# Two transformer blocks on one core: the index key and index weights come from one set of turned products

## The diff under test

The wide slab holds the key once and the weights behind it, so that one set of turned products gives the key on partitions 0 to 63 and the weights on partitions 64 to 71, with tokens along the free axis. VectorE copies the weights out, writes the key to both halves of the partitions, and TensorE turns the weights back by two transposes behind unit 3; VectorE scales them then. The 48 token-by-token products of 8 columns are gone. The list of semaphores of two stages is adapted.

```diff
@@ -222,11 +222,11 @@
         att1 = stage("att1", ATT)
         w_out = stage("w_out", "acc_ready", **slabs(4))
         l0 = stage("l0", LAYER)
-        mlp = stage("mlp", FUSED, **slabs(4 * (DFF1 // 512)))
+        mlp = stage("mlp", "unit_ready crossed evac hid_ready hi_ready ht_ready acc_ready", **slabs(4 * (DFF1 // 512)))
         l1 = stage("l1", LAYER)
         ffa = stage("ffa", FUSED, **slabs(3 * (DFF2 // 256)))
         a_in = stage("a_in", PROJ, **slabs(15))
-        idx = stage("idx", "rel_ready relu_ready rel_used sel_ready")
+        idx = stage("idx", "rel_ready relu_ready rel_used wi_copied wi_turned")
         att2 = stage("att2", ATT)
         a_out = stage("a_out", "acc_ready", **slabs(4))
         ffb = stage("ffb", FUSED, **slabs(3 * (DFF2 // 256)))
@@ -1007,11 +1007,11 @@
                 if u.kind == "wide":
 
                     dve.wait_ge(n2.rb_ready, n2.rows + 1)
-                    nc.vector.tensor_tensor(reg[:, KI:KI + SEQ], mm[:, n % 2, 0:SEQ], rb[:, :], ALU.mult)
-                    for t in range(TT):
-                        ins = nc.vector.tensor_scalar(
-                            st[:, WI + 8 * t:WI + 8 * t + 8], mm[:, n % 2, SEQ + 8 * t:SEQ + 8 * t + 8],
-                            st[:, RSTD + t:RSTD + t + 1], HEADS ** -0.5, ALU.mult, ALU.mult)
+                    nc.vector.tensor_copy(reg[64:64 + HEADS, SEL:SEL + SEQ], mm[64:64 + HEADS, n % 2, 0:SEQ])\
+                      .then_inc(idx.wi_copied, 1)
+                    for half in range(2):
+                        ins = nc.vector.tensor_tensor(reg[64 * half:64 * half + 64, KI:KI + SEQ],
+                                                      mm[0:64, n % 2, 0:SEQ], rb[0:64, :], ALU.mult)
                     ins.then_inc(stg.evac, 1)
                     return
 
@@ -1030,6 +1030,12 @@
                 else:
                     ins = nc.vector.tensor_scalar(to, mm[:, n % 2, :], u.factor, None, ALU.mult)
                 ins.then_inc(stg.evac, 1)
+                if stg is a_in and n == GATE_UNIT + 1:
+                    dve.wait_ge(idx.wi_turned, 1)
+                    for t in range(TT):
+                        step(nc.vector.tensor_scalar(st[:, WI + 8 * t:WI + 8 * t + 8], tp[:, 0, 8 * t:8 * t + 8],
+                                                     st[:, RSTD + t:RSTD + t + 1], HEADS ** -0.5,
+                                                     ALU.mult, ALU.mult))
 
 
             for j in range(2):
@@ -1275,11 +1281,6 @@
                     pe.wait_ge(lo_done, u.m + 1)
                     for k in range(KD):
                         ins = product(mm[:, n % 2, 0:SEQ], wide(u.m, k, 0, P), x_all(k), k == 0, k == KD - 1)
-                    if stg is a_in:
-                        for t in range(TT):
-                            for k in range(KD):
-                                ins = product(mm[:, n % 2, SEQ + 8 * t:SEQ + 8 * t + 8], x_tile(k, t),
-                                              wide(u.m, k, P, 8), k == 0, k == KD - 1)
                     ins.then_inc(slab_used, 1)
 
             def out_part(stg, t, j, half):
@@ -1729,6 +1730,13 @@
             for n, u in enumerate(A_UNITS[:-2]):
                 if n >= 2:
                     project(a_in, n, u)
+                if n == GATE_UNIT + 1:
+                    pe.wait_ge(idx.wi_copied, 1)
+                    for t in range(TT):
+                        ins = nc.tensor.transpose(tp[:, 0, 8 * t:8 * t + 8],
+                                                  reg[64:64 + HEADS, SEL + t * P:SEL + (t + 1) * P],
+                                                  idf[64:64 + HEADS, 64:64 + HEADS])
+                    ins.then_inc(idx.wi_turned, 1)
                 if n in INDEX_AFTER:
                     index_scores(INDEX_AFTER[n])
 
@@ -1822,7 +1830,7 @@
     gate[:, :HEADS] = w_in[:, fout:fout + HEADS]
     qi, ki = 3 * D, 3 * D + HEADS * DI
     key = w_mix[:, ki:ki + DI]
-    index = np.concatenate([key, key, w_mix[:, ki + DI:ki + DI + HEADS]], 1)
+    index = np.concatenate([key, w_mix[:, ki + DI:ki + DI + HEADS]], 1)
 
     def ffn(l, i):
         up, down = a["ffn_w_in_2"][l, i], a["ffn_w_out_2"][l, i]
```

## The program it belongs to

```python
def mixer_a(h, w_in, w_out, rel_table):          # S = 256, D_MODEL = 1024, IDX_HEADS = 8, IDX_DIM = 64
    q, k, v, qi, ki, wi = jnp.split(h @ w_in, A_SPLITS, axis=-1)
    qi = qi.reshape(B_, S, IDX_HEADS, IDX_DIM)
    wi = wi * (IDX_HEADS ** -0.5)
    ...                                          # for each block of 128 queries:
        rel = jax.nn.relu(jnp.einsum('bthd,bsd->bths', qib, ki) * (IDX_DIM ** -0.5))
        score = jnp.einsum('bth,bths->bts', wib, rel)
        score = jnp.where(causal[None], score, -jnp.inf)
        _, idx = lax.top_k(score, top_k)         # 64 keys for each query
    ...                                          # attention over the chosen keys, then out @ w_out
```

## Baseline

| | before |
|---|---|
| median of 3 runs | 1439.56 us |
| the profiled execution's own time | 1439.64 us |
| its span | 1437.9 us |
| TensorE busy (matmuls) | 1397.2 us, 97% |
| VectorE busy | 964.4 us, 67% |
| ScalarE busy | 676.7 us, 47% |
| TensorE in the chain that ended last | 91% |
| VectorE in that chain | 4% |
| ScalarE in that chain | 2% |
| mean DMA rate | 181 GB/s |

### Its profile

One profiled execution on the slowest core, in us unless ns is written; L12 is line 12 of the kernel. 1 busy time (PEld: TensorE's weight loads), 2 busy tenths in 40 slices (PEclk: granted clock), 3 DMA queues, 4 the chain that ended last, 5 costly groups with the idle time before them and its releaser, 6 DMA issues.

```text
span 1437.9 us, 18745 instructions
## 1 busy us (share of the span) xinstructions
PE 1397.2 (97%) x7560; PEld 1199.0 (83%) x7560; DVE 964.4 (67%) x1172; ACT 676.7 (47%) x824; POOL 48.2 (3%) x76
## 2 busy tenths in 40 slices
PE   6999999999999999999999999999999999999997
PEld 5878888888888889887888888888888788888886
DVE  5536666577666666776766668666668777686664
ACT  5432543346444552346544555455553544564542
POOL 1001000011000000002000000000000000000000
PEclk9879999999999999999999999999999999999999
DMA  8512745535555544244545536554384455365540
GB/s 326 207 44 104 291 176 193 203 131 205 211 199 179 200 152 179 84 154 163 224 178 202 204 120 234 195 187 175 122 307 171 157 204 192 138 232 197 204 157 30
DMA packets 37734, 259.93 MB, mean 181 GB/s; under 512 B 4345, under 2 KB 4385, under 8 KB 7697
## 3 DMA queue, kind: packets, MB, share of 16 engines
q1 hardware_dynamic: 34272, 245.38, 46.1%
q0 software_dynamic: 3376, 13.34, 2.7%
HBM read 257.65 MB, written 2.63 MB: 181 GB/s over the span
## 4 chain that ended last, share of the span: by engine, by line
PE 91%; DVE 4%; ACT 2%; issue 1%; DMA 1%; POOL 0%; DVEq 0%; POOLq 0%; SPq 0%; ACTq 0%
PE tp L1364 12%; PE mm L1364 12%; PE acc L1213 10%; PE acc L1215 9%; PE acc L1214 9%; PE tp L1365 6%; PE mm L1365 6%; PE mm L1213 5%; PE mm L1214 5%; PE mm L1215 5%; PE tp L1368 2%; PE mm L1368 2%; ACT whi L486 1%; DVE wlo L735 1%; PE tp L1367 1%
## 5 line engine op out<-in xcount | busy, mean ns | idle before, releaser
L735 DVE TENSOR_TENSOR wlo<-raw,whi 128x2048 fp32r<-128x2048 f32 x232 | 529.1, 2288 | 58.9 <-ACT whi L486 58.6
L486 ACT ACTIVATE whi<-raw 128x2048 fp32r<-128x2048 f32 x232 | 441.9, 1910 | 39.5 <-DMA raw<-slabs_dram 32.1
L1364 PE MATMUL mm<-xt,whi 128*128 128x512 f32 x784 | 281.7, 398 | 1.9 <-DVE xt L808 1.9
L1364 PE MATMUL tp<-xt,whi 128*128 128x512 f32 x784 | 281.0, 397 | 0.0
L1213 PE MATMUL acc<-whi,ht 128*128 128x512 f32 x576 | 228.0, 396 | 2.0 <-DVE ht L848 1.1
L1215 PE MATMUL acc<-whi,ht 128*128 128x512 f32 x576 | 225.1, 391 | 0.0
L1214 PE MATMUL acc<-wlo,ht 128*128 128x512 f32 x576 | 224.9, 391 | 0.0
L1365 PE MATMUL tp<-xt,wlo 128*128 128x256 f32 x784 | 219.9, 281 | 0.0
L1365 PE MATMUL mm<-xt,wlo 128*128 128x256 f32 x784 | 219.9, 281 | 0.0
L1364 PEld LDWEIGHTS mm<-xt,whi 128*128 128x128 f32 x784 | 147.5, 188 | 34.6 <-DVE xt L808 2.3
L1364 PEld LDWEIGHTS tp<-xt,whi 128*128 128x128 f32 x784 | 147.5, 188 | 32.1
(11 more groups left out here) (191 smaller groups left out, 1810.0 us busy)
## 6 DMA issues: line engine op xcount, KB each, us to landing
raw<-slabs_dram SPq DMA_DIRECT2D x232, 1024.0 KB, 4.9
vec<-vectors_dram POOLq DMA_DIRECT2D x12, 512.0 KB, 5.9
tables_dram<-table_dram POOLq DMA_DIRECT2D x1, 1536.0 KB, 10.2
hlf<-x_turned_dram SPq DMA_DIRECT2D x2, 512.0 KB, 6.8
h<-x_dram POOLq DMA_DIRECT2D x2, 512.0 KB, 4.4
htf<-tables_dram POOLq DMA_DIRECT2D x1, 1024.0 KB, 6.3
htf<-vectors_dram POOLq DMA_DIRECT2D x1, 1024.0 KB, 9.0
h<-bands_dram POOLq DMA_DIRECT2D x1, 768.0 KB, 9.0
```

The source lines that it names most:

```text
L486: nc.scalar.activation(whi[:, m % RING, :], raw[:, m % RAW, :], ACT.Copy).then_inc(hi_done, 1)
L735: nc.vector.tensor_tensor(wlo[:, m % RING, :], raw[:, m % RAW, :], whi[:, m % RING, :], ALU.subtract).then_inc(lo_done, 1)
L1364: nc.tensor.matmul(both, w[0], xt[:, :, k, :], start=k == 0, stop=False)
```

## Timing with the edit

Change in run time: -0.36%.

| | before | after |
|---|---|---|
| median | 1436.19 us (11 runs, 1434.64 to 1440.36) | 1431.13 us (11 runs, 1430.71 to 1434.82) |
| ratio of the times | 1 | 0.9964, 95% interval 0.9954 to 0.9975 |
| the profiled execution's own time | 1439.64 us | 1431.13 us |
| its span | 1437.9 us | 1429.4 us |
| TensorE busy (matmuls) | 1397.2 us | 1387.0 us |

The kernel is 5.1 us faster by the medians, 0.36%. The two profiled spans differ by 8.5 us, more than the medians, since the profiled run of before is one of its longer ones.

A forecast was written before the change was run, and what follows sets the result against it. TensorE was taken to bound the kernel here: 8.7 us saved, less the 2.4 us wait, VectorE's 0.6 us lateness and 0.2 to 0.3 us of transposes, makes 5.4 us less; predicted 1434.2 us, between 1430.0 and 1438.5 us.

The forecast's parts named there:

- The products cost 7.0 us of TensorE's time.: Behind unit 2's key products: removing the 48 products of 8 columns, from 527.26 to 534.29 us, saves 7.0 us.
- They also held the clock down, into unit 3, for 1.7 us.: Unit 3 takes 7.4 us where equal unit 4 takes 5.75 us; if the clock stays up, 1.7 us more is saved.
- TensorE then waits 2.4 us for the evacuation of unit 1, behind three subtractions.: Before unit 3, which writes unit 1's bank: TensorE, ready at 527.26 us, waits until 529.67 us, giving back 2.4 us.
- I expect the new wait to do the same: Wait before unit 3: leaves the clock at 1.00, like an idle time of about 2 us near 609 us.
- VectorE is 0.6 us late for unit 4.: Unit 4's evacuation and the first index scores start about 0.6 us later than unit 4's products allow.
- The transposes take 0.2 to 0.3 us.: The two added TensorE transposes behind unit 3 give back 0.2 to 0.3 us.

## Looking back

### Why the time came out near the forecast, and which step failed

The main cause of the gain is the removal of 48 matmuls of 8 columns, which cost 7.0 us of TensorE's time and sent its clock down to half. The projection runs in units: 0 and 1 are values, 2 is the index key with the index weights, 3 and 4 are the index queries. From the evacuation of unit 0 to that of unit 4 the profile of before has 25.8 us and that of after 21.8 us, 4.05 us less. With the 48 products alone put back into the changed kernel, this stretch takes 26.2 us again.

- **The products cost 7.0 us of TensorE's time.** Right. Unit 3 started 7.0 us after unit 2's key products, of which nothing was hidden.
- **They also held the clock down, into unit 3, for 1.7 us.** Right, a little less. Unit 3 took 7.2 us where 48 products at 0.12 us make 5.76 us, about 1.5 us. That narrowness is the reason, and not how many there are or how close they stand, is borne out by a kernel in which the same 48 products were 128 columns wide: at the same distance of 0.11 us the clock stayed at 1.00, in its one trace.
- **TensorE then waits 2.4 us for the evacuation of unit 1, behind three subtractions.** Right: it waited 2.3 us in the trace.
- **"I expect the new wait to do the same", that is, to leave the clock at 1.00.** This is the step that failed. The clock fell to half 1.4 us after the wait and stayed there for 3.4 us; unit 3 took 7.3 instead of 5.75 us, 1.6 us more. With the wait filled by other products the clock stayed at 1.00 and the stretch was 1.5 us shorter. The evidence was one wait of 2 us, near 609 us, without a fall. That wait lies in the second attention, and every kernel has it. There was no fall behind it in the changed kernel either, but one that cost 1.7 us in two others, which came to it 1.3 and 2.0 us earlier: the kernel with the wait before unit 3 filled, and one in which VectorE makes one subtraction fewer before it evacuates unit 1. So a wait that leaves the clock alone in one trace doesn't prove that another will.
- **VectorE is 0.6 us late for unit 4.** It didn't show: the slower unit 3 gave it time, and it stood idle for 1.7 us before that evacuation. The backlog is real. With unit 1 evacuated earlier, and so the wait before unit 3 removed, VectorE was late by about 1.8 us, TensorE waited 2.5 us instead of 0.8 us for unit 4's evacuation, and only 1.9 of 3.8 us were won.
- **The transposes take 0.2 to 0.3 us.** They took 0.4 us, by the distance of the products around them.

The sum as measured is 7.0 + 1.5 - 2.5 - 1.6 - 0.4 = 4.0 us (2.5 us from the end of the last product's turn to the next start), against 5.4 us forecast. The medians moved by 5.1 us, but the likeness to 5.4 us is partly luck: about 1 us of it isn't explained by the edited lines. The level of the forecast, 1434.2 us, was 3.1 us too high because it started from 1439.56 us, the median of three runs, where eleven runs gave 1436.19 us. The 31 runs made later gave 1438.95 us, against which the change would be worth 7.8 us; so the closeness of 5.1 us to the forecast says little, and the 4.05 us of the stretch is the firmer figure.

What stays open is that 1 us. The clock falls and rises at other places of the kernel, in the first attention and near 1120 us, and not for equally long in every trace. The profiled run of the kernel before had a fall near 1120 us that the profiled run after had not (0.91 against 1.00 over 20 us). Nor had any of the four variants, not even the one with the 48 products put back, which came to that place 2.3 us earlier than the kernel before. So the products alone don't bring this fall about; whether it depends on the moment of arrival wasn't tried.

The Trainium skill, page "TensorE: Matmul & The Clock Gate", Part 1, says of the window over which the activity behind the clock is watched that "it's free-running — it doesn't reset when your kernel starts", and that the moment of a transition varies with it. By that rule the same wait may or may not lower the clock, depending on when it comes. The traces agree: waits of 2.08 and 2.09 us at the same place of the program, with the granted clock at 0.73 over the 6.4 us behind one and 1.00 behind the other; of six traces, two have a fall there.

### What to carry to other kernels

A run of very narrow matmuls (here 48 of 8 columns) on a path that TensorE bounds can cost more than its own time: it can take the clock down for what follows, so compute narrow columns beside wide ones in one set of products and turn the result, if the other side's work is small. Before counting all of such a removal as gained, look for what the freed engine runs into next (here the evacuation of a bank, held up behind the splitting of slabs), and count the clock as at risk wherever a removal turns narrow work into an idle wait. A whole-program time that moves by several microseconds from run to run can't price a change of this size; two landmarks in the trace around the edit can, as long as one also reads whether a fall of the clock lies between them (here worth about 1.5 us).

### What the runs showed of the hardware

The distance between two products, each with its load of a stationary operand, was 0.112 us with 8 columns and 0.112 us with 128 columns, and 0.120 us with 256 columns, at a granted clock of 1.00, and 0.213 us at 0.50 both with 8 and with 256. So at a clock of 1.00 8 columns cost as much as 128. The Trainium skill, page "TensorE: Matmul & The Clock Gate", section "Back-to-back issue gap", says that in a stream of load and matmul pairs both set the spacing, which agrees; its figure of about 81 ns for 128 columns is lower than the 112 ns of this kernel's `fp32r` operands, and the measurement decides.

A gapless TensorE can still lose its clock: it was busy in the records without a gap when the clock fell to 0.50, 3.3 and 4.0 us after the first product of 8 columns in two traces; with 128 columns in their place the clock stayed at 1.00 over all 5.3 us of them.
